# Recurrence scan of the RWKV-7 mixing stage: the eight heads go through each level of the block inverse together instead of as two groups of four

## The chip, the cores and the metric

The kernel runs on one core of one Trainium2 chip. The metric is device time in microseconds (us), from one launch to its end; a lower time is better. A core has five engines that run side by side and wait for each other through semaphores: TensorE (PE; its weight loads are shown apart as PEld), VectorE (DVE), ScalarE (ACT), GpSimd (POOL) and SyncE (SP), which starts transfers.

## The reference

The program computes a whole two-block network on 512 tokens of width 1024, in float32. The change touches one stage of its second block: the recurrence of RWKV-7, with 8 heads of 64 features.

```
def step(state, inp):
    r_t, w_t, k_t, v_t, a_t, b_t = inp
    sa = jnp.einsum("bhvk,bhk->bhv", state, a_t)
    state = (state * w_t[:, :, None, :]
             + sa[..., None] * b_t[:, :, None, :]
             + v_t[..., None] * k_t[:, :, None, :])
    return state, jnp.einsum("bhvk,bhk->bhv", state, r_t)
```

## The kernel before

The recurrence is not run token by token. The 512 tokens are cut into TT = 4 chunks of P = 128. Inside a chunk the effect of all its steps on each other is a triangular system of 128 x 128 for each head, and the kernel needs the inverse of its matrix (identity minus a strictly triangular matrix L). It builds that inverse by doubling: first all diagonal blocks of 2 x 2, then blocks of 4, 8, 16, 32, 64 and at last 128. These are the LEVELS = 6 levels of the inverse, numbered 0 to 5. Levels 0 to 4 stay inside the two 64 x 64 diagonal blocks (B = 64) of each head, so that all their products are 64 x 64 x 64, one in the upper and one in the lower half of the partitions. Level 5 joins the two halves, with one product a head.

One level is a round trip through four engines:

1. GpSimd cuts the blocks that this level joins out of L (`joining`, into `part`).
2. TensorE multiplies them with the inverse so far (`times_inverse`, L2143, or L2146 at level 5) into PSUM banks 4 and 5.
3. ScalarE copies the product to `prod` (L2316).
4. TensorE multiplies again (`join`): once for the transposed inverse (L2163, banks 6 and 7; L2166 at level 5) and once for the inverse itself (L2171, banks 4 and 5).
5. VectorE adds both to `invs` (L2416) and `invs_t` (L2417); at level 5 it copies the corner block (L2419).

The heads are held by parity: even heads (group g = 0) have banks 4 and 6, odd heads (g = 1) banks 5 and 7. In the kernel before, every step of a level is done for group 0 and then for group 1, each with its own semaphore count, so that one group's copy or add runs while TensorE works on the other group.

Between the steps of the inverse of chunk c stands other work, put there by hand. `after(c, s)` is called twice a level, with s = 2l between `times_inverse` and `join`, and s = 2l + 1 behind `join`. It holds the last products of chunk c - 1 (s = 0 to 3), the first products of chunk c + 1 (s = 4: `pair(c + 1, INVERSE)`, L2106, and s = 5: `LOWER`), and the masked products and transposes that chunk c itself needs later (s = 6 to 10; L2116, L2122, L2127). For chunk 0 only s = 4 and s = 5 hold anything, and for chunk 3 there is nothing at s = 4 and s = 5. All queues are in program order on each engine; the order is written out and no scheduler changes it.

Of the kernel before, what the change touches and what calls it, by code (L numbers as in the profile page):

```python
# [9 lines left out]
ALU = mybir.AluOpType  # L10
# [3 lines left out]
P = 128  # L14
# [161 lines left out]
def build_program(nc, aps, out_t, stop=99):  # L176
# [8 lines left out]
    with ctx:  # L185
# [1824 lines left out]
        LEVELS = 6  # L2010
        HALVES = 2 * LEVELS
        pair_mm, pair_done = sig("pair_products_ready"), sig("pair_products_masked")
# [21 lines left out]
        with ExitStack() as local, nc.Block() as block:  # L2034
# [14 lines left out]
            def at_head(h):  # L2049

                return (h % 2) * 4 + h // 2
# [8 lines left out]
            def half(buf, g):  # L2060
                return buf[:, 4 * g:4 * g + 4, :]
# [19 lines left out]
            def of(b):  # L2081
                return slice(b * B, (b + 1) * B)
# [11 lines left out]
            def _(pe):  # L2094
# [35 lines left out]
                def times_inverse(c, l):  # L2130
                    low, inv = lows[c % 2], invs[c % 2]
                    for g in range(2):
                        if l < LEVELS - 1:
                            pe.wait_ge(part_ready.sem, (c * (LEVELS - 1) + l) * 2 + g + 1)
                        if l == 0:
                            pe.wait_ge(inverse_first.sem, c + 1)
                        else:
                            pe.wait_ge(inverse_stepped.sem, (c * (LEVELS - 1) + l - 1) * 2 + g + 1)
                        for h in range(g, 8, 2):
                            cols = slice((h // 2) * B, (h // 2 + 1) * B)  # L2140
                            if l < LEVELS - 1:
                                for b in range(2):
                                    mm = nc.tensor.matmul(psum[of(b), 4 + g, cols], part[of(b), at_head(h), :], inv[of(b), at_head(h), :],  # L2143
                                                          start=True, stop=True)
                            else:
                                mm = nc.tensor.matmul(psum[of(1), 4 + g, cols], crosses[c % 2][of(0), at_head(h), :], inv[of(0), at_head(h), :],  # L2146
                                                      start=True, stop=True)
                        mm.then_inc(times_l.sem, 1)

                def join(c, l):  # L2150
                    inv_t = invs_t[c % 2]
                    for g in range(2):
                        n = c * HALVES + 2 * l + g
                        pe.wait_ge(prod_copied.sem, n + 1)
                        if n >= 2:
                            pe.wait_ge(stepped.sem, n - 1)
                        if l == 0:
                            pe.wait_ge(inverse_t_first.sem, c + 1)
                        for h in range(g, 8, 2):
                            cols = slice((h // 2) * B, (h // 2 + 1) * B)  # L2160
                            if l < LEVELS - 1:
                                for b in range(2):
                                    mm = nc.tensor.matmul(psum[of(b), 6 + g, cols], prod[of(b), at_head(h), :], inv_t[of(b), at_head(h), :],  # L2163
                                                          start=True, stop=True)
                            else:
                                mm = nc.tensor.matmul(psum[of(0), 6 + g, cols], prod[of(1), at_head(h), :], inv_t[of(1), at_head(h), :],  # L2166
                                                      start=True, stop=True)
                        if l < LEVELS - 1:
                            for h in range(g, 8, 2):
                                for b in range(2):  # L2170
                                    mm = nc.tensor.matmul(psum[of(b), 4 + g, (h // 2) * B:(h // 2 + 1) * B], inv_t[of(b), at_head(h), :],  # L2171
                                                          prod[of(b), at_head(h), :], start=True, stop=True)
                        mm.then_inc(joined.sem, 1)

# [35 lines left out]
                def after(c, s):  # L2210
                    if c:
# [6 lines left out]
                        if s == 1:  # L2218
                            pe.wait_ge(x0_copied.sem, c)
                            pe.wait_ge(stepped.sem, HALVES * c)  # L2220
                            sa_products(c - 1)
# [57 lines left out]
            def _(act):  # L2279
# [31 lines left out]
                for c in range(TT):  # L2311
                    for l in range(LEVELS):
                        for g in range(2):
# [6 lines left out]
                    act.wait_ge(stepped.sem, c * HALVES + 2 * (LEVELS - 1))  # L2320
                    for b in range(2):
                        nc.scalar.activation(inv_t_all[of(b), :, of(b)], invs_t[c % 2][of(b), :, :], ACT.Copy)
# [4 lines left out]
            def _(pool):  # L2327
# [6 lines left out]
                def joining(c, l):  # L2334
                    for g in range(2):
                        if l:
                            pool.wait_ge(times_l.sem, c * HALVES + 2 * (l - 1) + g + 1)
                        elif c:
                            pool.wait_ge(times_l.sem, (c - 1) * HALVES + 2 * (LEVELS - 2) + g + 1)
                        nc.gpsimd.tensor_tensor(half(part, g), half(lows[c % 2], g), block_mask(2 + l, 4), ALU.mult).then_inc(part_ready.sem, 1)  # L2340
                nc.gpsimd.memset(inv_t_all[:, :, :], 0.0)
# [12 lines left out]
            def _(dve):  # L2354
# [55 lines left out]
                for c in range(TT):  # L2410
                    for l in range(LEVELS):
                        after(c, 2 * l)
                        for g in range(2):
                            dve.wait_ge(joined.sem, c * HALVES + 2 * l + g + 1)
                            if l < LEVELS - 1:
                                nc.vector.tensor_tensor(half(invs[c % 2], g), half(invs[c % 2], g), blocks4(4 + g), ALU.add).then_inc(inverse_stepped.sem, 1)  # L2416
                                nc.vector.tensor_tensor(half(invs_t[c % 2], g), half(invs_t[c % 2], g), blocks4(6 + g), ALU.add).then_inc(stepped.sem, 1)  # L2417
                            else:
                                nc.vector.tensor_copy(half(inv_t_all, g)[of(0), :, of(1)], blocks4(6 + g)[of(0), :, :]).then_inc(stepped.sem, 1)  # L2419
                        after(c, 2 * l + 1)  # L2420
# [419 lines left out]
```

## Time and profile before

| | us |
|---|---|
| median of 3 runs | 3138.36 (3138.21 to 3138.57) |
| profiled execution, own time | 3138.59 |
| its span in the profile | 3136.8 |
| the scan in the trace | about 2202 to 2339 |

The span is the time from the first to the last instruction of the profiled execution. "PEclk" or the granted clock is the share of TensorE's full clock that the chip allowed. The scan is one of some dozen stages, and takes about 137 us of the 3136.8.

### The profile page before, as it was taken

The page shows a single profiled execution, that of the slowest core. Times are in us where ns is not written, and L with a number is a line of the kernel's source. Part 1 is how long each engine was busy: PE and PEld are TensorE (multiplying, and loading weights), DVE is VectorE, ACT ScalarE, POOL GpSimd, SP SyncE. Part 2 cuts the span into 40 slices and gives each one's busy share as a digit, 9 for nine tenths or more (in the row PEclk, how much of TensorE's full clock was granted, in tenths as well). Part 3 has the DMA queues.
Part 4 walks back from the last instruction along what each step waited for, and adds up shares of the span by engine and source line. Part 5 has one row for each costly group of instructions (what it writes and reads, how often), then busy time and mean ns, then how long its engine had stood idle before and what let it go on. Part 6 is the DMA issues. An engine that isn't in the chain of part 4 may idle for free. (4 is left out here: it accounts for less than half of the span.)

```text
span 3136.8 us, 42849 instructions
## 1 busy us (share of the span) xinstructions
PE 2993.3 (95%) x15804; PEld 2383.2 (76%) x15804; DVE 1710.7 (55%) x3032; ACT 1074.7 (34%) x1544; POOL 421.4 (13%) x281
## 2 busy tenths in 40 slices
PE   8997999999999999999999999899998989999998
PEld 6645778878878888788888888677876778678886
DVE  4663479979935565444444444567445444444444
ACT  3334323234434333222233332423224333432222
POOL 0100034454432331000000000020310000000000
PEclk9998999999999999999999999999998999999999
DMA  3201323445555554333333323221002233122222
GB/s 135 85 26 54 113 96 125 140 169 216 215 189 206 207 198 149 114 121 120 120 127 120 120 94 113 85 94 61 9 2 88 87 110 105 54 82 86 95 94 72
DMA packets 107055, 352.89 MB, mean 112 GB/s; under 512 B 11681, under 2 KB 12705, under 8 KB 105410
## 3 DMA queue, kind: packets, MB, share of 16 engines
q1 hardware_dynamic: 106946, 351.42, 32.9%
q8 instruction: 70, 1.15, 0.1%
q14 instruction: 39, 0.32, 0.0%
HBM read 298.95 MB, written 52.43 MB: 112 GB/s over the span
## 5 line engine op out<-in xcount | busy, mean ns | idle before, releaser
L140 ACT ACTIVATE weights_hi<-weights_raw 128x1024 fp32r<-128x1024 f32 x459 | 478.6, 1053 | 717.3 <-PE psum L157 391.4
L148 DVE TENSOR_TENSOR weights_lo<-weights_raw,weights_hi 128x1024 fp32r<-128x1024 f32 x399 | 504.9, 1272 | 93.0 <-ACT weights_hi L140 91.8
L171 PE MATMUL psum<-act_hi,weights_hi 128*128 128x512 f32 x1272 | 506.0, 398 | 16.9 <-DVE act_lo L293 9.2
L157 PE MATMUL psum<-inner_hi,weights_hi 128*128 128x512 f32 x1280 | 506.5, 396 | 2.1 <-DVE inner_lo L1607 2.1
L157 PE MATMUL psum<-inner_lo,weights_hi 128*128 128x512 f32 x1280 | 505.6, 395 | 0.0
L157 PE MATMUL psum<-inner_hi,weights_lo 128*128 128x512 f32 x1280 | 505.6, 395 | 0.0
L171 PE MATMUL psum<-act_lo,weights_hi 128*128 128x512 f32 x1272 | 503.6, 396 | 0.0
L171 PE MATMUL psum<-act_hi,weights_lo 128*128 128x512 f32 x1272 | 503.5, 396 | 0.0
L171 PEld LDWEIGHTS psum<-act_hi,weights_hi 128*128 128x128 f32 x1272 | 239.4, 188 | 80.3 <-issue 18.5
L157 PEld LDWEIGHTS psum<-inner_hi,weights_hi 128*128 128x128 f32 x1280 | 239.9, 187 | 64.1 <-DVE inner_lo L1607 4.2
L157 PEld LDWEIGHTS psum<-inner_hi,weights_lo 128*128 128x128 f32 x1280 | 239.9, 187 | 58.8
L157 PEld LDWEIGHTS psum<-inner_lo,weights_hi 128*128 128x128 f32 x1280 | 239.9, 187 | 58.4
L171 PEld LDWEIGHTS psum<-act_hi,weights_lo 128*128 128x128 f32 x1272 | 239.6, 188 | 58.0
L171 PEld LDWEIGHTS psum<-act_lo,weights_hi 128*128 128x128 f32 x1272 | 239.6, 188 | 57.6 <-issue 0.5
L1489 DVE TENSOR_TENSOR x<-x,psum 128x512 f32<-128x512 f32 x96 | 65.9, 686 | 312.2 <-PE psum L157 312.2
L148 POOL TENSOR_TENSOR weights_lo<-weights_raw,weights_hi 128x1024 fp32r<-128x1024 f32 x60 | 149.5, 2494 | 376.6 <-ACT weights_hi L140 376.6
L1468 DVE TENSOR_TENSOR inner_activated<-psum,rstd 128x512 f32<-128x512 f32 x96 | 66.4, 691 | 215.8 <-PE psum L171 215.8
L1444 ACT ACTIVATE inner_activated<-inner_activated 128x512 f32<-128x512 f32 x96 | 60.7, 633 | 310.4 <-DVE inner_activated L1468 310.4
L1329 PEld LDWEIGHTS psum<-hot 128*128 128x128 f32 x1024 | 133.8, 192 | 28.6 <-DVE hot L1281 11.5
L1329 PE MATMUL psum<-hot 128*128 128x128 f32 x1024 | 137.1, 277 | 11.6 <-DVE hot L1288 5.5
L171 PE MATMUL psum<-mlp_act_hi,weights_hi 128*128 128x512 f32 x320 | 128.5, 402 | 6.1 <-PEq L402 3.3
L1281 DVE TENSOR_TENSOR hot<-psum,picks_t 128x512 f32<-128x512 f32 x192 | 125.5, 683 | 9.2 <-PE psum L1329 6.8
(380 smaller groups left out, 4333.2 us busy)
## 6 DMA issues: line engine op xcount, KB each, us to landing
weights_raw<-in_u_experts SPq DMA_DIRECT2D x256, 512.0 KB, 3.5
gates_dram<-gates_stage SPq DMA_DIRECT2D x8, 4096.0 KB, 12.2
gates_of_group<-gates_dram SPq DMA_DIRECT2D x16, 2048.0 KB, 11.9
weights_raw<-in_u_mlp SPq DMA_DIRECT2D x64, 512.0 KB, 3.3
ups_dram<-up_products SPq DMA_DIRECT2D x64, 256.0 KB, 2.2
up_group<-ups_dram SPq DMA_DIRECT2D x8, 2048.0 KB, 8.9
weights_raw<-in_u_in SPq DMA_DIRECT2D x24, 512.0 KB, 3.9
weights_raw<-in_u_merge SPq DMA_DIRECT2D x24, 512.0 KB, 3.3
```

The costliest lines, as they stand in the source:

```text
L140: self.nc.scalar.activation(self.hi[slot][:, :, :], self.raw[:, slot, :].rearrange("p (c n) -> p c n", c=C), ACT.Copy).then_inc(self.hi_re ...
L148: eng.tensor_tensor(self.lo[slot][:, :, :], self.raw[:, slot, :].rearrange("p (c n) -> p c n", c=C), self.hi[slot][:, :, :].bitcast(F32), ...
L157: mm = self.nc.tensor.matmul(out, w[slot][:, c, :], a[:, c, :], start=c == 0 and n == 0, stop=c == C - 1 and n == 2)
L171: mm = self.nc.tensor.matmul(out, w[slot][:, c, :], a[:, j, 0:tokens], start=first and n == 1, stop=last and n == 3 * len(chunks))
L1281: return nc.vector.tensor_tensor(hot[:, :, :], places_of_keys.unsqueeze(1).to_broadcast([P, QUAD, P]), picks_t[:, r, bass.ds(i * LOOP_TOKE ...
L1329: mm = nc.tensor.matmul(psum[:, k, t * P:(t + 1) * P], hot1[c % HOTS][:, t, :], hot2[c % HOTS][:, t, :], start=True, stop=True)
L1444: nc.scalar.activation(raw_act[:, k % 2, :], raw_act[:, k % 2, :], function).then_inc(activated.sem, 1)
L1468: nc.vector.tensor_tensor(raw_act[:, k % 2, :], psum[:, k % RING, :], rstd[:], ALU.mult).then_inc(read.sem, 1)
L1489: nc.vector.tensor_tensor(x[:, d, :], x[:, d, :], psum[:, 4 + d % RING, :], ALU.add).then_inc(out_free.sem, 1)
```

## The change

The loops over the two groups are taken away. Each step of a level is done for all eight heads: one GpSimd instruction instead of two, 16 products in a row, one ScalarE copy over both banks, and one VectorE add each for `invs` and `invs_t`. Every semaphore counts once a level where it counted twice. In `join` the order of the two products changes also: the products for `invs` come first, all 16 of them, with a semaphore step of their own, and then the 16 for `invs_t`; before, each group had its 8 products for `invs_t`, then its 8 for `invs`, and one semaphore step. No product is added or left out, and the calls of `after` stay where they are.

```
 def times_inverse(c, l):
-    for g in range(2):
-        if l < LEVELS - 1:
-            pe.wait_ge(part_ready.sem, (c * (LEVELS - 1) + l) * 2 + g + 1)
...
-            pe.wait_ge(inverse_stepped.sem, (c * (LEVELS - 1) + l - 1) * 2 + g + 1)
-        for h in range(g, 8, 2):
...
-        mm.then_inc(times_l.sem, 1)
+    if l < LEVELS - 1:
+        pe.wait_ge(part_ready.sem, c * (LEVELS - 1) + l + 1)
...
+        pe.wait_ge(inverse_stepped.sem, c * (LEVELS - 1) + l)
+    for h in range(8):
+        cols = slice((h // 2) * B, (h // 2 + 1) * B)
         if l < LEVELS - 1:
+            for b in range(2):
+                mm = nc.tensor.matmul(psum[of(b), 4 + h % 2, cols], part[of(b), at_head(h), :], inv[of(b), at_head(h), :],
+                                      start=True, stop=True)
...
+    mm.then_inc(times_l.sem, 1)
+
+def join(c, l):
+    inv_t, n = invs_t[c % 2], c * LEVELS + l
+    pe.wait_ge(prod_copied.sem, n + 1)
+    if n:
+        pe.wait_ge(stepped.sem, n)
+    if l == 0:
+        pe.wait_ge(inverse_t_first.sem, c + 1)
+    if l < LEVELS - 1:
+        for h in range(8):
+            for b in range(2):
+                mm = nc.tensor.matmul(psum[of(b), 4 + h % 2, (h // 2) * B:(h // 2 + 1) * B], inv_t[of(b), at_head(h), :],
+                                      prod[of(b), at_head(h), :], start=True, stop=True)
+        mm.then_inc(joined.sem, 1)
+    for h in range(8):
+        cols = slice((h // 2) * B, (h // 2 + 1) * B)
+        if l < LEVELS - 1:
+            for b in range(2):
+                mm = nc.tensor.matmul(psum[of(b), 6 + h % 2, cols], prod[of(b), at_head(h), :], inv_t[of(b), at_head(h), :],
+                                      start=True, stop=True)
...
+    mm.then_inc(joined.sem, 1)
```

On ScalarE, GpSimd and VectorE:

```
-for g in range(2):
-    act.wait_ge(times_l.sem, c * HALVES + 2 * l + g + 1)
-    made = slice(0, P) if l < LEVELS - 1 else of(1)
-    nc.scalar.activation(half(prod, g)[made, :, :], blocks4(4 + g)[made, :, :], ACT.Copy).then_inc(prod_copied.sem, 1)
+act.wait_ge(times_l.sem, c * LEVELS + l + 1)
+made = slice(0, P) if l < LEVELS - 1 else of(1)
+nc.scalar.activation(by_parity(prod[made, :, :]), blocks8(4)[made, :, :, :], ACT.Copy).then_inc(prod_copied.sem, 1)
...
-        nc.gpsimd.tensor_tensor(half(part, g), half(lows[c % 2], g), block_mask(2 + l, 4), ALU.mult).then_inc(part_ready.sem, 1)
+    nc.gpsimd.tensor_tensor(part[:, :, :], lows[c % 2][:, :, :], block_mask(2 + l, 8), ALU.mult).then_inc(part_ready.sem, 1)
...
-        dve.wait_ge(joined.sem, c * HALVES + 2 * l + g + 1)
-        if l < LEVELS - 1:
-            nc.vector.tensor_tensor(half(invs[c % 2], g), half(invs[c % 2], g), blocks4(4 + g), ALU.add).then_inc(inverse_stepped.sem, 1)
-            nc.vector.tensor_tensor(half(invs_t[c % 2], g), half(invs_t[c % 2], g), blocks4(6 + g), ALU.add).then_inc(stepped.sem, 1)
+        dve.wait_ge(joined.sem, n + 1)
+        nc.vector.tensor_tensor(by_parity(inv[:, :, :]), by_parity(inv[:, :, :]), blocks8(4), ALU.add).then_inc(inverse_stepped.sem, 1)
+        dve.wait_ge(joined.sem, n + 2)
+        nc.vector.tensor_tensor(by_parity(inv_t[:, :, :]), by_parity(inv_t[:, :, :]), blocks8(6), ALU.add).then_inc(stepped.sem, 1)
```

TensorE's order in chunk 0, levels 3 and 4 and the first step of level 5, in the kernel before (`chunk_l_part` is `part`, `chunk_l_inverse` is `prod`):

```order
L2143 MATMUL psum<-chunk_inverse,chunk_l_part 64x64 x16
L2163 MATMUL psum<-chunk_inverse_t,chunk_l_inverse 64x64 x8
L2171 MATMUL psum<-chunk_l_inverse,chunk_inverse_t 64x64 x8
L2163 MATMUL psum<-chunk_inverse_t,chunk_l_inverse 64x64 x8
L2171 MATMUL psum<-chunk_l_inverse,chunk_inverse_t 64x64 x8
L2143 MATMUL psum<-chunk_inverse,chunk_l_part 64x64 x16
L2163 MATMUL psum<-chunk_inverse_t,chunk_l_inverse 64x64 x8
L2171 MATMUL psum<-chunk_l_inverse,chunk_inverse_t 64x64 x8
L2163 MATMUL psum<-chunk_inverse_t,chunk_l_inverse 64x64 x8
L2171 MATMUL psum<-chunk_l_inverse,chunk_inverse_t 64x64 x8
L2146 MATMUL psum<-chunk_inverse,chunk_l_t_across 64x64 x8
```

The same place in the changed kernel, where L2141, L2158, L2165 and L2144 stand for L2143, L2171, L2163 and L2146:

```order
L2141 MATMUL psum<-chunk_inverse,chunk_l_part 64x64 x16
L2158 MATMUL psum<-chunk_l_inverse,chunk_inverse_t 64x64 x16
L2165 MATMUL psum<-chunk_inverse_t,chunk_l_inverse 64x64 x16
L2141 MATMUL psum<-chunk_inverse,chunk_l_part 64x64 x16
L2158 MATMUL psum<-chunk_l_inverse,chunk_inverse_t 64x64 x16
L2165 MATMUL psum<-chunk_inverse_t,chunk_l_inverse 64x64 x16
L2144 MATMUL psum<-chunk_inverse,chunk_l_t_across 64x64 x8
```

The four short runs of `join` have become two long ones, the one for `invs` is now in front, and nothing stands between `times_inverse` and `join`, as before.

ScalarE's order at the end of chunk 0 and the start of chunk 1, before:

```order
L2316 ACTIVATE chunk_l_inverse<-psum 128x256 x10
L2316 ACTIVATE chunk_l_inverse<-psum 64x256 x2
L2322 ACTIVATE chunk_inverse_t_all<-chunk_inverse_t 64x8x64 x2
L2316 ACTIVATE chunk_l_inverse<-psum 128x256 x2
L2293 ACTIVATE chunk_x<-psum 128x512
```

And in the changed kernel (L2312 stands for L2316):

```order
L2312 ACTIVATE chunk_l_inverse<-psum 128x512 x5
L2312 ACTIVATE chunk_l_inverse<-psum 64x512
L2318 ACTIVATE chunk_inverse_t_all<-chunk_inverse_t 64x8x64 x2
L2312 ACTIVATE chunk_l_inverse<-psum 128x512
L2290 ACTIVATE chunk_x<-psum 128x512
```

Two copies of 256 columns have become one of 512, at the same place of the queue.

## Rows read from the trace of the kernel before

**Rows 1.** Head of the page and its row of TensorE and the others.

```profile
span 3136.8 us, 42849 instructions
...
PE 2993.3 (95%) x15804; PEld 2383.2 (76%) x15804; DVE 1710.7 (55%) x3032; ACT 1074.7 (34%) x1544; POOL 421.4 (13%) x281
```

**Rows 2.** Windows: us, busy time by engine, then granted clock.

```profile
2200.00:2230.00 30.00, 25.22 (x708) 23.70 (x708) 17.47 (x33) 5.34 (x12) 15.27 (x17) 0.94 0.08 20
...
2262.00:2295.00 33.00, 33.00 (x808) 31.15 (x808) 17.30 (x35) 10.30 (x22) 10.27 (x12) 1.00 0.01 3
```

**Rows 3.** Timeline, chunk 0, level 1: start, us, engine, line, operation.

```profile
2215.35 0.58 PEld L2143 LDWEIGHTS psum<-chunk_inverse,chunk_l_part 64*64 64x64 f32 x16
...
2215.64 0.42 DVE L2416 TENSOR_TENSOR chunk_inverse<-chunk_inverse,psum 128x256 f32<-128x256 f32 x1 [0.18 <-PE psum L2171]
...
2216.11 0.38 ACT L2316 ACTIVATE chunk_l_inverse<-psum 128x256 f32<-128x256 f32 x1 [2.73 <-PE psum L2143]
...
2216.18 0.57 PEld L2143 LDWEIGHTS psum<-chunk_inverse,chunk_l_part 64*64 64x64 f32 x16 [0.25 <-issue]
...
2216.64 0.58 PEld L2163 LDWEIGHTS psum<-chunk_inverse_t,chunk_l_inverse 64*64 64x64 f32 x16
...
2218.51 0.58 PEld L2143 LDWEIGHTS psum<-chunk_inverse,chunk_l_part 64*64 64x64 f32 x16
```

**Rows 4.** Timeline of TensorE's weight loads, chunk 0, other levels.

```profile
2211.80 1.01 PEld L2143 LDWEIGHTS psum<-chunk_inverse,chunk_l_part 64*64 64x64 f32 x32
...
2223.25 0.13 PEld L2143 LDWEIGHTS psum<-chunk_inverse,chunk_l_part 64*64 64x64 f32 x1
...
2226.34 0.55 PEld L2143 LDWEIGHTS psum<-chunk_inverse,chunk_l_part 64*64 64x64 f32 x16
...
2229.01 0.46 PEld L2171 LDWEIGHTS psum<-chunk_l_inverse,chunk_inverse_t 64*64 64x64 f32 x12
...
2231.38 0.42 PEld L2166 LDWEIGHTS psum<-chunk_inverse_t,chunk_l_inverse 64*64 64x64 f32 x6 [0.32 <-ACT chunk_l_inverse L2316]
```

**Rows 5.** Groups by line and shape, 2205 to 2330 us.

```profile
L2293 ACT ACTIVATE chunk_x<-psum 128x512 f32<-128x512 f32 x4 | 2.4, 597 | 7.9 <-PE psum L2182 7.9
...
L2361 DVE TENSOR_TENSOR chunk_inverse<-psum,block_masks 128x512 f32<-128x512 f32 x4 | 2.8, 692 | 6.4 <-DMA chunk_masks<-in_rwkv_chunk_masks 5.0 <-PE psum L2106 1.3
...
L2330 POOL TENSOR_TENSOR chunk_inverse_t<-chunk_l_t,block_masks 128x512 f32<-128x512 f32 x4 | 5.1, 1265 | 0.0
...
L2143 PE MATMUL psum<-chunk_inverse,chunk_l_part 64*64 64x64 f32 x640 | 23.9, 221 | 0.4
```

**Rows 6.** Timeline of TensorE, chunk 1: levels 0, 2 and 5.

```profile
2232.75 2.00 PE L2182 MATMUL psum<-rwkv_by_token,chunk_lak 128*128 128x64 f32 x16
...
2236.69 2.00 PE L2187 MATMUL psum<-chunk_x,chunk_inverse_t_all 128*128 128x64 f32 x16
...
2245.61 0.27 PE L2106 MATMUL psum<-rwkv_b,rwkv_kk 64*64 64x64 f32 x1
...
2246.26 0.27 PE L2163 MATMUL psum<-chunk_inverse_t,chunk_l_inverse 64*64 64x64 f32 x1
...
2259.65 1.14 PE L2146 MATMUL psum<-chunk_inverse,chunk_l_t_across 64*64 64x64 f32 x16
...
2260.72 0.66 PE L2127 MATMUL psum<-ident,rwkv_b 128*128 128x128 f32 x4
...
2261.31 0.91 PE L2166 MATMUL psum<-chunk_inverse_t,chunk_l_inverse 64*64 64x64 f32 x12
```

**Rows 7.** Timeline, chunk 3, levels 2 and 3.

```profile
2309.35 1.15 PE L2143 MATMUL psum<-chunk_inverse,chunk_l_part 64*64 64x64 f32 x32
...
2312.59 1.34 PE L2143 MATMUL psum<-chunk_inverse,chunk_l_part 64*64 64x64 f32 x32
...
2313.86 1.16 PE L2116 MATMUL psum<-rwkv_kk,rwkv_projections 64*128 64x128 f32 x16
```

**Rows 8.** Windows, just behind the last chunk's inverse.

```profile
2332.00:2336.00 4.00, 3.59 (x32) 3.26 (x34) 0.00 (x0) 0.35 (x1) 0.00 (x0) 0.50 0.02 4
```

More of the change, by code:

```diff
@@ L2010, in build_program @@
         LEVELS = 6
-        HALVES = 2 * LEVELS
         pair_mm, pair_done = sig("pair_products_ready"), sig("pair_products_masked")
@@ L2130, in times_inverse @@
                 def times_inverse(c, l):
-                    low, inv = lows[c % 2], invs[c % 2]
-                    for g in range(2):
+                    inv = invs[c % 2]
+                    if l < LEVELS - 1:
+                        pe.wait_ge(part_ready.sem, c * (LEVELS - 1) + l + 1)
+                    if l == 0:
+                        pe.wait_ge(inverse_first.sem, c + 1)
+                    else:
+                        pe.wait_ge(inverse_stepped.sem, c * (LEVELS - 1) + l)
+                    for h in range(8):
+                        cols = slice((h // 2) * B, (h // 2 + 1) * B)
@@ L2148, in times_inverse @@
-                        mm.then_inc(times_l.sem, 1)
-                def join(c, l):
-                    inv_t = invs_t[c % 2]
-                    for g in range(2):
[L2153 to L2160, printed above, removed]
-                            if l < LEVELS - 1:
[L2162 to L2173, printed above, removed]
@@ new lines, in times_inverse @@
+                    mm.then_inc(times_l.sem, 1)
[4 more added lines that the diff above has]
+                        pe.wait_ge(stepped.sem, n)
+                    if l == 0:
+                        pe.wait_ge(inverse_t_first.sem, c + 1)
[10 more added lines that the diff above has]
+                                mm = nc.tensor.matmul(psum[of(b), 6 + h % 2, cols], prod[of(b), at_head(h), :], inv_t[of(b), at_head(h), :],
+                                                      start=True, stop=True)
+                        else:
+                            mm = nc.tensor.matmul(psum[of(0), 6 + h % 2, cols], prod[of(1), at_head(h), :], inv_t[of(1), at_head(h), :],
+                                                  start=True, stop=True)
+                    mm.then_inc(joined.sem, 1)
@@ L2334, in joining @@
                 def joining(c, l):
[L2335 to L2339, printed above, removed]
-                        nc.gpsimd.tensor_tensor(half(part, g), half(lows[c % 2], g), block_mask(2 + l, 4), ALU.mult).then_inc(part_ready.sem, 1)
+                    if l:
+                        pool.wait_ge(times_l.sem, c * LEVELS + l)
+                    elif c:
+                        pool.wait_ge(times_l.sem, (c - 1) * LEVELS + LEVELS - 1)
+                    nc.gpsimd.tensor_tensor(part[:, :, :], lows[c % 2][:, :, :], block_mask(2 + l, 8), ALU.mult).then_inc(part_ready.sem, 1)
                 nc.gpsimd.memset(inv_t_all[:, :, :], 0.0)
@@ L2412, in _ @@
                         after(c, 2 * l)
-                        for g in range(2):
-                            dve.wait_ge(joined.sem, c * HALVES + 2 * l + g + 1)
-                            if l < LEVELS - 1:
-                                nc.vector.tensor_tensor(half(invs[c % 2], g), half(invs[c % 2], g), blocks4(4 + g), ALU.add).then_inc(inverse_stepped.sem, 1)
-                                nc.vector.tensor_tensor(half(invs_t[c % 2], g), half(invs_t[c % 2], g), blocks4(6 + g), ALU.add).then_inc(stepped.sem, 1)
-                            else:
-                                nc.vector.tensor_copy(half(inv_t_all, g)[of(0), :, of(1)], blocks4(6 + g)[of(0), :, :]).then_inc(stepped.sem, 1)
+                        n = c * (2 * LEVELS - 1) + 2 * l
+                        if l < LEVELS - 1:
+                            inv, inv_t = invs[c % 2], invs_t[c % 2]
+                            dve.wait_ge(joined.sem, n + 1)
+                            nc.vector.tensor_tensor(by_parity(inv[:, :, :]), by_parity(inv[:, :, :]), blocks8(4), ALU.add).then_inc(inverse_stepped.sem, 1)
+                            dve.wait_ge(joined.sem, n + 2)
+                            nc.vector.tensor_tensor(by_parity(inv_t[:, :, :]), by_parity(inv_t[:, :, :]), blocks8(6), ALU.add).then_inc(stepped.sem, 1)
+                        else:
+                            dve.wait_ge(joined.sem, n + 1)
+                            nc.vector.tensor_copy(by_parity(inv_t_all[of(0), :, of(1)]), blocks8(6)[of(0), :, :, :]).then_inc(stepped.sem, 1)
                         after(c, 2 * l + 1)
```

14 lines of the change are left out of this document (3 added, 11 removed).

## The prediction, made before the changed kernel was run

> **What bounds the kernel now.** I read the page first: TensorE is busy for 2993.3 of 3136.8 us, 95% [rows 1], and the scan is a stretch of 137 us between other stages, so a change in it can only be worth what the scan's own end moves. Then I cut the scan into windows, to see where TensorE waits at all [rows 2]. In 2262 to 2295 us, chunk 2, it is busy for all 33.00 us, with VectorE at 17.30, ScalarE at 10.30 and GpSimd at 10.27: the other engines are far from full, and the side work of `after` fills the gaps of the round trip. In 2200 to 2230, chunk 0, it is busy for 25.22 of 30, and there a level is bounded by its round trip. So what to read is the time of one level of chunk 0, edge by edge, and the places in chunks 1 to 3 where `after` has little.
>
> Level 1 of chunk 0 shows the round trip [rows 3]. A product is two records. Group 0's 8 products start at 2215.35 and the second step's follow each other without a gap, 16 records in 0.47 us (from 2216.18 to 2216.64), 58 ns a product. ScalarE starts group 0's copy at 2216.11, 0.29 behind the last of them (2215.82), and takes 0.38. Group 1's products could start at 2215.82 but start at 2216.18, as VectorE's add for group 1 runs from 2215.64 to 2216.06 and TensorE goes on 0.12 behind it. That 0.36 us is the only gap of the level: `join` starts right at 2216.64, and the next level at 2218.51. A level is 3.16 us, of which 48 products are 2.80.
>
> The split into groups thus hides ScalarE's copy wholly and leaves 0.36 of VectorE's add. The question is what is left when both are undone.
>
> **The change, edge by edge.** Nothing is removed from TensorE: 960 products stay (three lines like L2143's, with 640 records, 320 products each [rows 5]). The terms are new gaps.
>
> Copy: TensorE sends 16 products (0.93), ScalarE starts about 0.28 behind, and one copy of 128x512 takes 0.60 (L2293, same shape, also from two banks [rows 5]); TensorE goes on behind it after 0 to 0.15 (today the copy ends at 2216.49 and `join` stands at 2216.64 [rows 3], so not more); I take 0.06. The gap between `times_inverse` and `join` is 0.28 + 0.60 + 0.06 = 0.94 us where `after` has nothing there.
>
> Add: the 16 products for `invs` now come first, so the add starts 0.93 + 0.29 behind `join`'s start, takes 0.69 (L2361's VectorE form, 128x512 from two banks [rows 5]), and TensorE may go on at 0.93 + 0.29 + 0.69 + 0.12 = 2.03, while its own 32 products end at 1.86. So 0.17 is left of the old 0.36.
>
> A bare level is 0.93 + 0.94 + 2.03 = 3.90 us.
>
> GpSimd's one instruction costs 1.27 (L2330, same shape and operands [rows 5]); it starts when `times_inverse` is done, and its result is needed 0.94 + 2.03 = 2.97 later, so it stays hidden, with 1.4 us to spare. At level 0 of chunk 0 `join` waits today for GpSimd's transposed first inverse; it starts four runs of 0.47 before 2215.35, at about 2213.48. The copy alone now gives 2211.80 + 0.93 + 0.94 = 2213.67, and GpSimd comes no later than today, so the copy decides.
>
> Chunk 0, level by level, before against after:
> - level 0: 2211.80 to 2215.35 [rows 3, 4] is 3.55; 3.90 after: +0.35
> - level 1: 3.16; 3.90: +0.74
> - level 2: `pair(1, INVERSE)`, 0.65 us (2245.61 to 2246.26 for the same work one chunk on [rows 6]), stands in the gap of 0.94 and leaves 0.29; `pair(1, LOWER)` behind `join` covers the add. Today the level has the gap of 0.36: -0.07
> - level 3: 2223.25 to 2226.34 is 3.09 [rows 4]; 3.90: +0.81
> - level 4: 2226.34 to 2229.01 + 0.47 is 3.14; 3.90: +0.76
> - level 5: today from 2229.48 to 2231.38 + 0.47, 2.37 [rows 4]. After, 8 products 0.93, gap 0.94 (64x512, bounded by the same 0.60), 8 products 0.93: 2.80, +0.43
>
> Sum for chunk 0: +3.02 us.
>
> Chunks 1 to 3: levels 0, 1, 3 and 4 have work of 1.0 us and more in both places; the products of `x0` alone are 2.00 [rows 6]. They hide 0.94 and stay at nothing; without that cover each would cost the +0.74 of a bare level. Level 2 of chunks 1 and 2 has only `INVERSE`: +0.29 each. At level 5 of chunk 1, `times_inverse` and `turn_b` run from 2259.65 to 2261.31, 1.66 us, without a gap [rows 6]; the copy now lets `join` start at 0.93 + 0.94 = 1.87, so +0.21, three times. In chunk 3 nothing is left at s = 4 and 5, so level 2 is bare: 2309.35 to 2312.59, 3.24, becomes 3.90, +0.66 [rows 7]. Level 3 gives 0.20 back, since from its start to the next work today takes 1.27 (2313.86 [rows 7]) against the 1.07 of an unhindered first step (2259.65 to 2260.72 [rows 6]). Chunks 1, 2, 3: 0.50 + 0.50 + 0.67 = +1.67.
>
> Behind the scan nothing changes. The total is 3.02 + 1.67 = +4.7 us. The profiled execution took 3138.59, 0.23 over the median, and would take 3143.3; against the median 3138.36 that is **3143.1**, 0.15% slower.
>
> Bounds: the copy could take as long as two of 0.38 end to end, 0.77 instead of 0.60, at some ten places: +1.7. The 0.17 behind the add may be nothing, at four levels: -0.7. The hand-over times (0.28, 0.06, 0.29, 0.12) may each be off by 0.05, at ten places each: 1 to 2 us either way. An order of side work that shifts against the stretches of half clock (0.50 in 2332 to 2336 [rows 8]) could give or cost 1 us.
>
> **The rivals.**
>
> *The products get faster (other side).* Today the 8 products of a group write one bank; after the change the heads alternate between two. If a bank that is written again at once slows its writer, the pace changes. For it: L2106, whose heads alternate between banks, sends 16 products in 0.65 us, 41 ns each [rows 6], against 58. If the 960 products all took 41, that is 16.3 us less, and with the gaps 3138.4 - 16.3 + 4.7 = 3126.8; at half the effect about 3135. It decides the sign from some 5 ns a product on. Against it: L2182 alternates between banks 0 and 1 and L2187 stays in bank 2, same shape, and both take 2.00 us for 16 records [rows 6]. And L2146, which uses only one quarter of the array, takes 1.07 us for 8 products, 134 ns or less each, twice the 58 of L2143 [rows 3, 6]: two quarters run side by side at full pace each, into the same bank. L2106 differs from them in which quarters follow each other, and that stays as it is. The Trainium skill, TensorEngine Tiling (Array Packing), Restrictions and Gotchas, says that different row tiles cannot access the same PSUM bank at once. By that rule the two halves of a head, which share a bank before and after, would run one after the other, and only neighbouring heads would gain; the twofold pace of L2143 speaks against it. Chance 8%.
>
> *The clock falls in chunk 0.* In 2200 to 2230 the mean is 0.94 and all later windows of the scan are at 1.00 [rows 2]; behind it, with two waits for ScalarE among small products, it is 0.50 [rows 8]. Chunk 0 would idle about 1.1 of 3.9 us a level. For each level's 2.80 us of products at half clock up to 2.8 us are added: 3145.9 for one, 3148.7 for two. Against it: behind the scan 32 records stand in 4 us [rows 8]; in chunk 0 a level keeps 96 in 3.9 us, nearly as dense as in the 708 of 30 us today, which ran at 0.94 [rows 2]. Chance 9%.
>
> *The split never bought that much.* If ScalarE's large copy hands over piece by piece, or VectorE's shorter total (0.69 for 0.84) shortens something in chunks 1 to 3, half of the terms go: 3140 to 3141. Nothing in the rows shows a copy that is read before its end. Chance 13%.
>
> **How the numbers follow.** The forecast has 70%, its own range 3141 to 3145.5. About 0.2%, 6.3 us, is what a measurement can tell from no change, that is below 3132.1 or above 3144.6. Of the 70%, 8 lie above 3144.6; the clock rival adds 9; the pace rival gives 7 to faster and 1 to same. Slower 17%, same 76%, faster 7%. The range 3139.8 to 3146.5 leaves out the pace rival and the greater part of the clock rival.
>
> **What the changed profile would show.** Right: in chunk 0 TensorE idles before `join` for 0.9 us with ScalarE as releaser, at levels 1, 3, 4 and 5, and for 0.1 to 0.2 before the next `times_inverse` with VectorE as releaser; level starts 3.9 us apart; chunk 2 still at 33 of 33; ScalarE's copies at 0.60, VectorE's adds at 0.69. Wrong: 16 products in much under 0.93 us, which is the pace rival; a granted clock under 1.00 inside the scan; a gap in chunks 1 to 3 at levels 0, 1, 3 or 4, where VectorE's larger add queues behind the masks of `after`; or GpSimd as a releaser.

## The result, and the profile after

The changed kernel takes 3145.36 us (median of 20 runs, 3141.41 to 3150.65); the kernel before, run beside it, 3139.35 (median of 20). The medians are 6.0 us apart; the ratio is 1.0017 with a 95% interval of 1.0010 to 1.0023, about 5.3 us slower, between 3.1 and 7.2. The forecast was +4.7. The profiled execution took 3146.39.

One of the 20 runs of the kernel before took 5288 us; why is not known. Without it the median of the kernel before is 3138.92.

The head of the page and its row of engines, after (before in [rows 1]):

```profile
span 3144.6 us, 42717 instructions
...
PE 2997.9 (95%) x15804; PEld 2392.7 (76%) x15804; DVE 1712.4 (54%) x2988; ACT 1071.2 (34%) x1520; POOL 418.4 (13%) x261
```

The span grew by 7.8 us, but not all of that is the change. The scan of the changed kernel starts late, though nothing ahead of it was touched. Its first product (TensorE's timeline, start, us, engine, line), first in the kernel before, then in the changed one:

```profile
2202.32 1.29 PE L2106 MATMUL psum<-rwkv_b,rwkv_kk 64*64 64x64 f32 x26 [3.75 <-PEq L1738]
```

```profile
2206.78 1.29 PE L2105 MATMUL psum<-rwkv_b,rwkv_kk 64*64 64x64 f32 x26 [3.75 <-PEq L1738]
...
2216.46 1.15 PE L2141 MATMUL psum<-chunk_inverse,chunk_l_part 64*64 64x64 f32 x32
```

(The second row is the first product of level 0.)

The scan thus starts 4.46 us later. So I measure the scan by itself, from this product to the first product with `chunk_lak` behind the last chunk's inverse. In the kernel before that one is at 2327.04:

```profile
2327.04 1.86 PEld L2182 LDWEIGHTS psum<-rwkv_by_token,chunk_lak 128*128 128x128 f32 x16
```

That is 124.72 us. In the changed kernel the same kind of product stands in L2179, and its first row behind each chunk's inverse marks that chunk's end. TensorE's timeline of the changed kernel has the four of them below; between them stand the rows of level 5 of chunk 1 and of levels 2 and 3 of chunk 3 that answer to [rows 6, 7]:

```profile
2240.36 2.00 PE L2179 MATMUL psum<-rwkv_by_token,chunk_lak 128*128 128x64 f32 x16
...
2267.58 1.14 PE L2144 MATMUL psum<-chunk_inverse,chunk_l_t_across 64*64 64x64 f32 x16
...
2269.41 0.97 PE L2168 MATMUL psum<-chunk_inverse_t,chunk_l_inverse 64*64 64x64 f32 x13
```

```profile
2272.28 2.00 PE L2179 MATMUL psum<-rwkv_by_token,chunk_lak 128*128 128x64 f32 x16
...
2305.07 2.00 PE L2179 MATMUL psum<-rwkv_by_token,chunk_lak 128*128 128x64 f32 x16
...
2317.93 1.15 PE L2141 MATMUL psum<-chunk_inverse,chunk_l_part 64*64 64x64 f32 x32
2319.78 1.15 PE L2158 MATMUL psum<-chunk_l_inverse,chunk_inverse_t 64*64 64x64 f32 x32 [0.70 <-ACT chunk_l_inverse L2312]
...
2321.81 1.15 PE L2141 MATMUL psum<-chunk_inverse,chunk_l_part 64*64 64x64 f32 x32
2322.89 1.16 PE L2115 MATMUL psum<-rwkv_kk,rwkv_projections 64*128 64x128 f32 x16
...
2336.22 2.00 PE L2179 MATMUL psum<-rwkv_by_token,chunk_lak 128*128 128x64 f32 x16
```

2336.22 - 2206.78 is 129.44 us: the scan is **4.72 us longer**. With the kernel before at 2232.75 [rows 6], 2264.18 (row below), 2296.49 and 2327.04, the chunks can be told apart. From level 0's first product (2211.80 before [rows 4], 2216.46 after), chunk 0 and the first step of chunk 1 take 23.90 against 20.95, and the next three stretches 31.92, 32.79 and 31.15 against 31.43, 32.31 and 30.55: +2.95, +0.49, +0.48 and +0.60. The last 0.20 is ahead of level 0, where VectorE waited that much longer for the masks' transfer.

```profile
2264.18 2.00 PE L2182 MATMUL psum<-rwkv_by_token,chunk_lak 128*128 128x64 f32 x16
```

Level 1 of chunk 0, after (timeline; answers to [rows 3]):

```profile
2220.31 1.04 PEld L2141 LDWEIGHTS psum<-chunk_inverse,chunk_l_part 64*64 64x64 f32 x32
...
2221.52 0.60 ACT L2312 ACTIVATE chunk_l_inverse<-psum 128x512 f32<-128x512 f32 x1 [3.27 <-PE psum L2141]
2221.57 1.26 POOL L2335 TENSOR_TENSOR chunk_l_part<-chunk_l_t,block_masks 128x512 f32<-128x512 f32 x1 [2.45 <-PE psum L2141]
2222.17 1.01 PEld L2158 LDWEIGHTS psum<-chunk_l_inverse,chunk_inverse_t 64*64 64x64 f32 x32 [0.82 <-ACT chunk_l_inverse L2312]
...
2223.10 1.02 PEld L2165 LDWEIGHTS psum<-chunk_inverse_t,chunk_l_inverse 64*64 64x64 f32 x32
...
2223.37 0.69 DVE L2412 TENSOR_TENSOR chunk_inverse<-chunk_inverse,psum 128x512 f32<-128x512 f32 x1 [2.24 <-PE psum L2158]
2224.17 1.00 PEld L2141 LDWEIGHTS psum<-chunk_inverse,chunk_l_part 64*64 64x64 f32 x31
```

`times_inverse` sends its 16 products from 2220.31. ScalarE starts its one copy at 2221.52, 0.28 behind the last of them (2221.24, at 0.93 us for the 16), and takes 0.60; `join` starts at 2222.17. TensorE has stood for 0.93 us, with ScalarE as the releaser (its idle time in the row is 0.82, counted from the modelled end). The add starts at 2223.37 and ends at 2224.06, and the next level's first product follows at 2224.17. The level takes 3.86 us against 3.16 before.

The groups of the scan, after (line, engine, shapes, count, busy us, mean ns, idle before; answers to [rows 5]):

```profile
L2335 POOL TENSOR_TENSOR chunk_l_part<-chunk_l_t,block_masks 128x512 f32<-128x512 f32 x20 | 26.3, 1315 | 78.7 <-PE psum L2141 72.7 <-DVE chunk_l_t L2356 6.0
L2141 PE MATMUL psum<-chunk_inverse,chunk_l_part 64*64 64x64 f32 x640 | 23.1, 221 | 0.0
...
L2412 DVE TENSOR_TENSOR chunk_inverse<-chunk_inverse,psum 128x512 f32<-128x512 f32 x20 | 13.6, 682 | 35.9 <-PE psum L2158 35.9
L2312 ACT ACTIVATE chunk_l_inverse<-psum 128x512 f32<-128x512 f32 x20 | 11.9, 597 | 56.3 <-PE psum L2141 56.1
...
L2363 DVE TENSOR_TENSOR chunk_inverse<-chunk_inverse,block_masks 128x512 f32<-128x512 f32 x4 | 5.9, 1486 | 0.0
```

The copy has 597 ns, the add 682, GpSimd's instruction 1315. TensorE's records are as many and as long as before. The last row is new: VectorE's `chunk_inverse<-chunk_inverse,block_masks`, 1486 ns in the mean, an operation that the change doesn't touch (673 before). It comes back below.

The windows of chunk 0 and chunk 2, after (answer to [rows 2]):

```profile
2204.00:2234.00 30.00, 23.47 (x636) 21.85 (x636) 17.38 (x23) 3.90 (x6) 12.51 (x10) 0.94 0.08 19
2272.00:2305.00 33.00, 32.90 (x788) 30.91 (x784) 16.88 (x22) 8.83 (x14) 9.69 (x8) 1.00 0.02 4
```

Chunk 0 has less TensorE work in the same 30 us, 23.47 of 30 (25.22 before [rows 2]); chunk 2 is at 32.90 of 33.00 where it was full.

### The profile page after: what moved, and what is told of

The parts are those of the page before. It is cut to its first block and busy times, and to the rows that moved or that the text cites. A ratio compares the mean times of both kernels' runs of the same rounds, so it can differ in the third digit from the quotient of the medians.

```text
span 3144.6 us, 42717 instructions
## 1 busy us (share of the span) xinstructions
PE 2997.9 (95%) x15804; PEld 2392.7 (76%) x15804; DVE 1712.4 (54%) x2988; ACT 1071.2 (34%) x1520; POOL 418.4 (13%) x261
```

## The experiments

The theory: TensorE waits because one copy of 512 columns starts only after all 16 products and is handed over only when it is complete; the wide add matters little. The rivals: the pace of the products and the banks; VectorE held up by GpSimd; the order of `join`. All stretches below are the same one, 124.72 before and 129.44 after; the expectations take it from the first weight load and have 124.75 and 129.47. The part of it ahead of level 0, which none of the kernels changes, takes 9.48 to 9.79 us in the nine traces, so differences of 0.3 us between two stretches show nothing. The times are medians, and the stretch is read in one execution of each kernel: for copy_split in one of 3138.10 us.

| kernel | copy | adds | GpSimd | join | stretch, us | chunk 0, level 3, us | time, us |
|---|---|---|---|---|---|---|---|
| before | by group | by group | by group | old | 124.72 | 3.14 | 3139 to 3140 |
| both_pool | by group | by group | by group | new | 123.87 | 3.40 | 3136.71 |
| both_split | by group | by group | wide | new | 124.61 | 3.77 | 3138.89 |
| copy_split | by group | wide | wide | new | 125.73 | 4.03 | 3142.39 |
| add_split | wide | by group | wide | new | 128.58 | 3.82 | 3144.82, one run |
| pool_split | wide | wide | by group | new | 129.42 | 3.99 | 3145.16, one run |
| changed kernel | wide | wide | wide | new | 129.44 | 4.03 | 3145.36 |
| copy_twice | wide, twice | wide | wide | new | 141.89 | 4.57 | 3157.80, one run |
| by_half | wide | wide | wide | new | 198.61 | 9.30 | 3212.81, one run |

In the kernels with anything by group the heads of a run go by group too (0, 2, 4, 6, 1, 3, 5, 7), except in pool_split, where they keep the changed kernel's order. The edits below show the engine that the kernel is about; TensorE's waits and semaphore steps go with it.

### copy_split: only ScalarE's copy by group again

```
-act.wait_ge(times_l.sem, c * LEVELS + l + 1)
-nc.scalar.activation(by_parity(prod[made, :, :]), blocks8(4)[made, :, :, :], ACT.Copy).then_inc(prod_copied.sem, 1)
+for g in range(2):
+    act.wait_ge(times_l.sem, (c * LEVELS + l) * 2 + g + 1)
+    nc.scalar.activation(half(prod, g)[made, :, :], blocks4(4 + g)[made, :, :], ACT.Copy).then_inc(prod_copied.sem, 1)
```

> The changed kernel with one part undone: ScalarE copies the products in two halves again, one for each group, and join takes a group as soon as its half is there. VectorE's adds and GpSimd's blocks stay for all eight heads. I measure the scan from its first product to the first product with chunk_lak behind chunk 3's inverse: 124.75 us in the kernel before, 129.47 in the changed one. Theory (hand-over of whole copies): a bare level of chunk 0 falls from 3.86 to about 3.22 us (0.47 + 0.28 + 0.38 + 0.06 to join, then 2.03), and levels 2 and 5 of chunks 1 to 3 lose their gaps; the stretch falls to 124.7, plus or minus 0.5. Rival (the loss is VectorE slowed by GpSimd, chunk_inverse at 1.75 us instead of 0.67): the stretch stays within 0.5 of 129.5. Rival (the order of banks matters): the heads go by group again here, so any cost of alternating banks would vanish too and 16 products would take other than 0.93 us.

Measured: 125.73 us, so 3.71 of the 4.72 us come back with this one part. The heads go by group here too, but so they do in add_split, which keeps the wide copy and gets only 0.86 us back. The ratio to the kernel before is 1.0005 (0.9996 to 1.0014). The direction and the bulk are the theory's; the end value is 1.0 us above the expected 124.7, and 0.8 of it is one level. Levels 1 and 4 go as expected, but level 3 of chunk 0 takes 4.03. Its timeline in copy_split:

```profile
2223.51 1.05 PEld L2142 LDWEIGHTS psum<-chunk_inverse,chunk_l_part 64*64 64x64 f32 x31
...
2224.25 0.87 ACT L2317 ACTIVATE chunk_l_inverse<-psum 128x256 f32<-128x256 f32 x2 [3.57 <-PE psum L2142]
...
2224.78 1.42 POOL L2340 TENSOR_TENSOR chunk_l_part<-chunk_l_t,block_masks 128x512 f32<-128x512 f32 x1 [3.17 <-PE psum L2142]
2224.99 1.76 DVE L2368 TENSOR_TENSOR chunk_inverse<-chunk_inverse,block_masks 128x512 f32<-128x512 f32 x1
...
2226.68 0.67 DVE L2417 TENSOR_TENSOR chunk_inverse<-chunk_inverse,psum 128x512 f32<-128x512 f32 x1
...
2227.46 1.04 PEld L2142 LDWEIGHTS psum<-chunk_inverse,chunk_l_part 64*64 64x64 f32 x32 [0.74 <-issue]
```

The copies are on time: `join` follows at 2224.74. But VectorE's operation on `chunk_inverse` and the masks starts at 2224.99, while GpSimd's instruction of 512 columns runs (2224.78 to 2226.20), and ends at 2226.75, after 1.76 us, where it took 0.67 in the kernel before. The add behind it starts at 2226.68 instead of some 0.7 earlier, and the next level at 2227.46. This is the second rival, real, but TensorE waits for it in one place only: in chunks 1 and 2 the side work covers it.

### add_split: only VectorE's adds by group again

```
-dve.wait_ge(joined.sem, n + 1)
-nc.vector.tensor_tensor(by_parity(inv[:, :, :]), by_parity(inv[:, :, :]), blocks8(4), ALU.add).then_inc(inverse_stepped.sem, 1)
+for g in range(2):
+    dve.wait_ge(joined.sem, n + g + 1)
+    nc.vector.tensor_tensor(half(inv, g), half(inv, g), blocks4(4 + g), ALU.add).then_inc(inverse_stepped.sem, 1)
```

(The same is done for `inv_t` and for level 5.)

> The changed kernel with the other part undone: VectorE adds by group (two adds of 256 columns each for the inverse and its transpose), the copy stays one of 512 columns. Theory: only the rest of the add's wait goes, 0.15 to 0.17 us at the four bare levels of chunk 0 and at level 2 of chunk 3; the stretch from the scan's first product to the first with chunk_lak behind chunk 3 goes from 129.47 to 128.7, and the gap before join stays at 0.9. Rival (the wide add is what costs, in that it queues behind the masks): it falls by 2 us or more.

Measured: 128.58, against an expected 128.7. The wide add costs 0.86 us in all while the copy is wide, and 1.12 while it is not (copy_split to both_split).

### both_split: copies and adds by group, join in the new order

> Copies and adds by group as in the kernel before, but the order of join as in the changed one: the products of both groups for the inverse first, those for the transposed inverse behind them. Theory: a bare level is 0.47 + 0.28 + 0.38 + 0.06 and 1.86 for join, 3.05 us, against 3.16 before and 3.86 after; the stretch is 124.0 us, 0.7 under the kernel before, and the time is within 1 us of the kernel before. Rival (the new order of join is itself part of the loss): the stretch is longer than 124.75.

The edits are those of the two kernels above together. Measured: 124.61 us, ratio 0.9996 (0.9987 to 1.0005). A bare level (1) is 3.10, within 0.05 of the expected. Level 3 is 3.77, for the reason seen in copy_split; without that the expected 124.0 would about be met.

### copy_twice: the suspected cost doubled

```
 nc.scalar.activation(by_parity(prod[made, :, :]), blocks8(4)[made, :, :, :], ACT.Copy).then_inc(prod_copied.sem, 1)
+act.wait_ge(prod_copied.sem, 2 * (c * LEVELS + l) + 1)
+nc.scalar.activation(by_parity(prod[made, :, :]), blocks8(4)[made, :, :, :], ACT.Copy).then_inc(prod_copied.sem, 1)
```

(`join` waits for the second copy.)

> The changed kernel with ScalarE's copy made twice, the second behind the first, and join waiting for the second: the suspected cost doubled. Theory: 0.65 us more wherever the copy is exposed. Chunk 0: all six levels, 3.9. Chunks 1 to 3: levels 2 and 5 0.65 each, levels 3 and 4 0.5 each, as the 1.09 us of side work there then no longer covers 1.59; level 0 and 1 nothing, covered by 1.9 us and more. 2.3 a chunk, 10.8 in all: the stretch goes from 129.47 to 140.3. Rival (TensorE is held by VectorE's queue, not by the copy): less than half of that.

Measured: 141.89, +12.45 where +10.8 was expected. From level 0 on the four stretches grow by 3.68, 5.00, 1.87 and 1.86; expected were 3.9, and 2.3 for each of the others. Chunk 2 is a little under because levels 3 and 4 grow by 0.31 each and not by 0.5; chunk 1 is 2.7 over. The timeline at the turn from chunk 0 to chunk 1 shows why, and the windows beside it:

```profile
2237.43 1.14 PE L2144 MATMUL psum<-chunk_inverse,chunk_l_t_across 64*64 64x64 f32 x16
...
2238.61 0.59 ACT L2312 ACTIVATE chunk_l_inverse<-psum 64x512 f32<-64x512 f32 x1 [3.17 <-PE psum L2144]
2239.24 0.59 ACT L2314 ACTIVATE chunk_l_inverse<-psum 64x512 f32<-64x512 f32 x1
...
2239.88 0.89 PEld L2168 LDWEIGHTS psum<-chunk_inverse_t,chunk_l_inverse 64*64 64x64 f32 x14 [1.44 <-ACT chunk_l_inverse L2314]
...
2241.72 3.60 PE L2179 MATMUL psum<-rwkv_by_token,chunk_lak 128*128 128x64 f32 x16
...
2245.24 1.97 PE L2158 MATMUL psum<-chunk_l_inverse,chunk_inverse_t 64*64 64x64 f32 x32
...
2247.00 1.85 PE L2165 MATMUL psum<-chunk_inverse_t,chunk_l_inverse 64*64 64x64 f32 x32
```

```profile
2242.00:2280.00 38.00, 36.24 (x776) 34.09 (x776) 17.25 (x22) 13.44 (x22) 10.66 (x8) 0.91 0.01 3
2280.00:2313.00 33.00, 31.24 (x768) 29.11 (x767) 17.24 (x22) 11.82 (x19) 8.80 (x7) 1.00 0.01 3
```

The second copy adds 0.63 to each wait, as meant (2238.61, 2239.24, then `join` at 2239.88). Then the 16 records of L2179 take 3.60 us where they take 2.00, and a run of L2158 takes 1.76 (2245.24 to 2247.00) where it takes 0.98 (2319.78 to 2320.76 in the changed kernel, in the rows of the matmuls). The granted clock of 2242 to 2280 is 0.91, and 1.00 in the next chunk: for a part of chunk 1 TensorE ran at 1.2 GHz instead of 2.4. Just before it, TensorE had stood 1.3 us at level 5 and 1.5 us and more at the bare levels. This is the clock rival of the prediction. It doesn't decide the changed kernel, whose chunk 2 is at 1.00 and whose chunk 0 window is at 0.94 as before. In the one run with a wait 0.63 longer it came, and chunk 1 took 2.7 us more than expected. Whether the longer wait set it off one run can't say.

### pool_split: only GpSimd's step by group again

```
-nc.gpsimd.tensor_tensor(part[:, :, :], lows[c % 2][:, :, :], block_mask(2 + l, 8), ALU.mult).then_inc(part_ready.sem, 1)
+for g in range(2):
+    nc.gpsimd.tensor_tensor(half(part, g), half(lows[c % 2], g), block_mask(2 + l, 4), ALU.mult).then_inc(part_ready.sem, 1)
```

> The changed kernel with only GpSimd's joining step undone: two instructions of 256 columns again. In the changed kernel VectorE's chunk_inverse<-chunk_inverse,block_masks takes 1.49 us in the mean (0.67 before) where it meets GpSimd's wide instruction. Theory (VectorE's operation is held for as long as one GpSimd instruction runs, so two short ones let it in between): its mean goes back to 0.7 to 0.9, level 3 of chunk 0 falls from 4.03 to about 3.88, and the scan stretch goes from 129.44 to 129.3: the contention is real but costs next to nothing while the copy is the longer chain. Rival (the contention makes the loss): the stretch falls by 2 us or more. Third: VectorE stays at 1.5 us, then the width of the instruction is not what holds it.

Measured: 129.42, no change. VectorE's operation, in VectorE's groups of pool_split:

```profile
L2364 DVE TENSOR_TENSOR chunk_inverse<-chunk_inverse,block_masks 128x512 f32<-128x512 f32 x4 | 4.3, 1080 | 0.0
```

1080 ns in the mean, between the 673 of the kernel before and the 1486 of the changed one. So the width of GpSimd's instruction does matter to VectorE, though the mean doesn't fall to the expected 700 to 900 ns, and it doesn't matter to the stretch while the wide copy is the longer chain. Level 3 takes 3.99 and not the expected 3.88. That GpSimd makes the loss is refuted.

### both_pool: all by group, join in the new order

> Copies, adds and GpSimd's step all by group, only the order inside join is the changed kernel's. With copies and adds by group and GpSimd's step wide, the stretch is 124.61, and level 3 of chunk 0 takes 3.77 us where a bare level takes 3.10. Theory: there VectorE, held by GpSimd, is the late one; with two short GpSimd instructions level 3 falls to 3.1 to 3.2 and the stretch to 124.0, under the 124.72 of the kernel before; the time itself lies within what separates two runs of one kernel. Rival (level 3 is long for another reason, as its place behind the pair products): the stretch stays at 124.6.

The edits of both_split and pool_split together. Measured: 123.87 us, as expected; level 3 falls from 3.77 to 3.40, and not to the expected 3.1 to 3.2. Its timeline (GpSimd, then VectorE twice), and behind it the same place in the kernel before:

```profile
2225.86 2.04 POOL L2341 TENSOR_TENSOR chunk_l_part<-chunk_l_t,block_masks 128x256 f32<-128x256 f32 x2 [3.01 <-PE psum L2142]
...
2226.09 1.22 DVE L2369 TENSOR_TENSOR chunk_inverse<-chunk_inverse,block_masks 128x512 f32<-128x512 f32 x1
...
2227.24 0.73 DVE L2419 TENSOR_TENSOR chunk_inverse<-chunk_inverse,psum 128x256 f32<-128x256 f32 x2
```

```profile
2224.09 1.96 POOL L2340 TENSOR_TENSOR chunk_l_part<-chunk_l_t,block_masks 128x256 f32<-128x256 f32 x2 [3.23 <-PE psum L2143]
...
2224.78 0.67 DVE L2368 TENSOR_TENSOR chunk_inverse<-chunk_inverse,block_masks 128x512 f32<-128x512 f32 x1
```

With two short instructions on GpSimd VectorE's operation gets through after 1.22 us instead of 1.76, and the add starts at 2227.24, as it ends. In the kernel before it took 0.67 at the same place. The difference is one that the edit brings in: in both_pool GpSimd starts its first half when the products of both groups are done, 1.30 us into the level, and VectorE's operation comes 0.23 behind it. In the kernel before GpSimd starts when group 0's products are done, 0.84 into the level (2224.09 - 2223.25 [rows 4]), and is at the end of its first half when VectorE comes at 2224.78. This is read from the two traces; no run changes that wait alone.

The stretch is 0.85 under the kernel before. That is what the new order of `join` is worth together with its waits: besides GpSimd's start, TensorE waits for both halves of `part` and of `invs_t` at once. The new order alone was not run. In time this version is 0.1% under the kernel before, by an interval that just leaves out no change: 3136.71 us against 3140.02 beside it, ratio 0.9989 (0.9980 to 0.9998). The expectation that no difference could be measured was too cautious by a hair. Of the 3.3 us only 0.85 are in the stretch; the rest is not in the part that was changed, and smaller than what separates two executions ahead of the scan (below).

### by_half: the order of the quarters of the array

```
-for h in range(8):
-    for b in range(2):
+for b in range(2):
+    for h in range(8):
         mm = nc.tensor.matmul(psum[of(b), 4 + h % 2, (h // 2) * B:(h // 2 + 1) * B], inv_t[of(b), at_head(h), :],
```

(in all three runs of a level.)

> The changed kernel with the products of a run in another order: all eight heads of the upper 64 partitions, then all eight of the lower, instead of upper and lower in turn; banks alternate by head as in the changed kernel. Theory (the pace comes from which quarter of TensorE's array follows which, not from the bank): one quarter alone sends 8 products in 0.93 us as L2146 does, so a run of 16 takes 1.86 instead of 0.93. 60 such runs would add 56 us less what the waits give back: the stretch goes from 129.4 to 175 to 185. Rival (the bank sets the pace, and alternating banks frees it): a run stays at 0.93 us or gets shorter.

Measured: 198.61 us. TensorE's timeline at the start of chunk 3, at full clock, then the window of chunk 0 and the first part of chunk 1, and one of the later chunks:

```profile
2365.67 1.72 PE L2158 MATMUL psum<-chunk_l_inverse,chunk_inverse_t 64*64 64x64 f32 x29
...
2367.40 1.67 PE L2165 MATMUL psum<-chunk_inverse_t,chunk_l_inverse 64*64 64x64 f32 x29
```

```profile
2218.00:2290.00 72.00, 69.26 (x760) 67.59 (x759) 11.51 (x17) 7.30 (x13) 10.57 (x9) 0.50 0.01 1
...
2300.00:2350.00 50.00, 49.81 (x939) 47.49 (x934) 19.97 (x28) 9.43 (x15) 12.65 (x10) 1.00 0.01 3
```

From 2365.67 to 2367.40 a run of 16 products takes 1.73 us instead of 0.98. The bank still alternates by head, as in the changed kernel, and helps nothing; what counts is that the upper and the lower half take turns. 1.73 is less than the expected 1.86, and no run says why. The stretch is longer than the expected 175 to 185, because from 2218 to 2290 the granted clock was 0.50: TensorE ran at 1.2 GHz through nearly all of chunk 0 and the first part of chunk 1. At full clock, in chunk 3, the stretch is 40.40 us against 31.15.

## Why the prediction was right, point by point

**Direction and size.** +4.7 was forecast, the trace has +4.72 in the scan and the ratio +5.3 (3.1 to 7.2). The median, 3145.36, is 2.3 us over the 3143.1; 1.0 of that is in the kernel before too, which has 3139.35 beside it and not 3138.36. By parts: chunk 0 +3.02 forecast and +2.95 measured; chunks 1, 2 and 3 +0.50, +0.50, +0.67 and +0.49, +0.48, +0.60. The 0.20 at the masks' transfer was not forecast and is not the change's: without it the scan has +4.52, so that 4.7 and 4.72 agree so closely is luck. That each of the six levels of chunk 0 comes within about 0.1 us of its forecast is not.

**The gap of 0.94 before join.** Measured 0.93. copy_split shows that it is this: undoing the copy alone returns 3.71 us. The Trainium skill, Perfetto Trace Analysis, Optimizing Scalar/DVE Operations, says that where these engines aren't saturated but cause bubbles on others, breaking up instructions may let work be done sooner; the trace agrees, with ScalarE busy for 10.30 of 33 us before [rows 2], and a shorter total in the changed kernel that bought nothing.

**The add.** 2.03 from `join`'s start to the next level forecast, 2.00 measured (2222.17 to 2224.17). The 0.17 that it leaves at bare levels is confirmed by add_split, 0.86 us in all.

**Levels of chunk 0.** Level 1: 3.90 forecast, 3.86 measured. Level 3 was also put at 3.90 and took 4.03: VectorE's masking, held by GpSimd, makes the add 0.1 late (the rest is not accounted for; in pool_split the add is on time and the level takes 3.99). The prediction saw no such wait. It named VectorE's queue behind the masks only for chunks 1 to 3, and there it is covered.

**Cover in chunks 1 to 3.** Held: level 1 of chunk 3 and the others with 1.0 us and more behind `times_inverse` show no wait. Level 5 of chunk 1 begins `join` at 2269.41, 1.83 behind 2267.58, against 1.66 before: +0.17, forecast +0.21. Level 2 of chunk 1, with `INVERSE` alone in the gap, begins `join` 1.84 behind `times_inverse`, against 1.52 before: +0.32, forecast +0.29. Level 2 of chunk 3 takes 3.88 (2317.93 to 2321.81), forecast 3.90, and from there to the side work it is 1.08, forecast 1.07.

**The rivals.** The faster products did not come: a run of 16 takes 0.93 us (2222.17 to 2223.10) with alternating banks as without, and by_half shows that the quarters' order sets the pace. The falling clock did not come in the changed kernel, and was there in copy_twice and by_half. The prediction read the 0.94 of 2200 to 2230 as the clock of chunk 0's levels. It belongs to the first products of the scan: the kernel before has 0.57 in 2202 to 2206 and then 1.00 through chunk 0 (line below), and the changed kernel 0.66 in 2206 to 2211 and 1.00 from 2211 to 2240. So the levels ran at full clock before and after; the clock stayed up as the prediction said, but the 0.94 that it compared a level with was not a level's. That the split bought little is refuted by copy_split.

```profile
2206.00:2232.00 26.00, 23.13 (x659) 21.55 (x659) 16.47 (x32) 6.73 (x16) 14.32 (x16) 1.00 0.02 6
```

**What was not forecast.** The spread. The kernel before repeated within 0.4 us in the three runs shown, but all but one of its 20 runs lie between 3138.0 and 3144.5. The range of 3139.8 to 3146.5 holds the changed kernel's median; single runs of it went up to 3150.7. The measured change lies just inside the 0.2% named as what can be told from no change.

## What to carry to other kernels

Merging two half-sized steps into one costs nothing on engines that nobody waits for and that hold up no other; on the engine that is waited for it turns an overlapped copy into an exposed one, here at the price of 0.28 us to its start, 0.60 for its whole length and 0.05 to the next product. Count it level by level: what stands between producer and consumer on the bounding engine, against delay plus copy, and only the excess counts. Of the change's two halves, the wider steps cost and the new order of the products, with its waits, did not: the kernel that took only the order had the shortest stretch of all, 0.85 us under the kernel before. They are worth trying apart.

## What the hardware showed that was not expected

**VectorE and GpSimd exclude each other, by the instruction.** VectorE's operation with two inputs from SBUF took 1.76 us where a GpSimd instruction of 512 columns had started 0.21 before it (copy_split), and 1.22 where the first of two of 256 columns had started 0.23 before it (both_pool). In the kernel before it took its 0.67 and GpSimd paid: the two halves from 2224.09 on took 1.96 us together, where the two at 2213.33 took 1.41. So either engine can be the one that waits. VectorE's operations that read PSUM beside one SBUF input kept their 0.67 to 0.69 (L2417's add at 2226.68 in copy_split, beside L2331 on GpSimd). The Trainium skill, SBUF — State Buffer, Who interferes with whom, says that the port pair shared by the two engines is an exclusive lock, and that a VectorE operation with two SBUF inputs contends with a GpSimd operation that reads SBUF. The trace agrees: the 1.76 ends 0.55 after GpSimd's instruction does. So a wider GpSimd instruction is also a longer hold.

**The same program ahead of the scan took 4.5 us more in one execution than in another.** Mean granted clock of the first 440 us, before and after (windows):

```profile
0.00:440.00 440.00, 395.50 (x1606) 279.83 (x1607) 227.92 (x438) 160.90 (x243) 25.22 (x23) 0.98 0.24 80
```

```profile
0.00:440.00 440.00, 395.18 (x1584) 280.72 (x1585) 224.37 (x433) 159.30 (x241) 23.47 (x22) 0.96 0.23 79
```

0.98 against 0.96, in code that is the same in both; from 440 to 2200 us both have 0.99. The nine traces agree with each other: the scan's first product stands at 2202.3 to 2202.8 in the three whose first 440 us have 0.98, at 2202.9 to 2205.5 in the five with 0.97, and at 2206.8 in the one with 0.96. So in these traces the time ahead of the scan, in code that none of the kernels changes, goes with the granted clock there, by up to 4.5 us. That would account for about half of the spread of 9 us among the runs of the changed kernel; the runs without a trace can't show it. A change of 1 us in a kernel of this length is seen in the trace of its stage, not in its time.
